# Sample attention in head pairs, in alternating column halves of TensorE

### What is the reference?

```python
def rmsnorm(x, g):
    xf = x.astype(jnp.float32)
    y = xf * lax.rsqrt(jnp.mean(xf * xf, axis=-1, keepdims=True) + EPS)
    return (y * g.astype(jnp.float32)).astype(x.dtype)

def cross_attend(h, k, v, w_q, w_o):            # D_MODEL 1024, 4 heads of 256, 256 memory tokens
    Bn, L, _ = h.shape
    q = (h @ w_q).reshape(Bn, L, N_XHEADS, XHEAD_DIM)
    s = jnp.einsum('blhd,bmhd->bhlm', q, k).astype(jnp.float32) * (XHEAD_DIM ** -0.5)
    p = jax.nn.softmax(s, axis=-1).astype(v.dtype)
    o = jnp.einsum('bhlm,bmhd->blhd', p, v).reshape(Bn, L, D_MODEL)
    return o @ w_o

def run_trunk(x, pool_prev, sconv_prev, cconv_prev, mem_k, mem_v, pos0, P):
    ...
        h = rmsnorm(x, P['norm_mix_g'][l])
        m, npool, nsc, ncc, vn = mixer_block(h, pool_prev[l], sconv_prev[l], cconv_prev[l], pos0, ...)
        x = x + m
        x = x + cross_attend(rmsnorm(x, P['norm_x_g'][l]), mem_k[l], mem_v[l], P['w_xq'][l], P['w_xo'][l])
        x = x + sq_relu_mlp(rmsnorm(x, P['norm_ffn_g'][l]), P['w_ff1'][l], P['w_ff2'][l])
    return rmsnorm(x, P['norm_f_g']), pools, sconvs, cconvs, vs

# reference(): one prompt of 1024 tokens against K and V computed from mem_prompt, and a second trunk run of
# 8 sequences of 8 tokens, each against its own cached K and V (cache_mem_k, cache_mem_v: 8 x 256 x 4 x 256)
    y_prompt, pool_p, sconv_p, cconv_p, _ = run_trunk(x_prompt, zp, zs, zc, mem_k_prompt, mem_v_prompt, 0, P)
    y_sample, pool_s, sconv_s, cconv_s, v_s = run_trunk(x_sample, state_pool, state_sconv, state_cconv,
                                                        cache_mem_k, cache_mem_v, PAST_LEN, P)
```

### Which lines change?

The four heads form two pairs. The even head of a pair writes partitions 0 to 63 of the pair's bank, the odd head partitions 64 to 127, and the matmuls of the two alternate; banks 4 and 5 are used in place of 4 to 7. The softmax, the copies and the scaling work on 128 partitions and two pairs in place of 64 partitions and four heads, and four transposes of 128x128 stand in place of eight of 64 rows, with an output pattern that keeps the order of the blocks.

```diff
--- before.py
+++ after.py
@@ -412,7 +412,7 @@
     v_hi = at("v_hi", [P, MT, D_MODEL], Q[1] + 49152, F32R)
     v_lo = at("v_lo", [P, MT, D_MODEL], Q[1] + 57344, F32R)
     ptm = at("ptm", [P, DEC_B, 2 * HEADS * N_SAMPLE], Q[1] + 49152)
-    p_s = at("p_s", [N_SAMPLE, D_MODEL], Q[1] + 65536)
+    p_s = at("p_s", [P, D_MODEL // 2], Q[1] + 65536)
     pt_hi = [at(f"pt_hi{i}", [P, MT, 512], (o_t + TILE, Q[1])[i], F32R) for i in range(2)]
     pt_lo = [at(f"pt_lo{i}", [P, MT, 512], (o_t + 2 * TILE, Q[1] + 4096)[i], F32R) for i in range(2)]
     qm = [at(f"qm{i}", [P, KT * N_SAMPLE], o_t + TILE + (i // 2) * TILE + (i % 2) * 2048) for i in range(4)]
@@ -540,6 +540,14 @@
         if p in (2, 3):
             return xs_tile(2 * j + 1)[:, HALVES[p - 2]]
         return x_res[:, 2 * j, HALVES[1 if p == 7 else 0]]
+
+    def sample_half(h):
+
+        return slice(N_SAMPLE * (h % 2), N_SAMPLE * (h % 2) + N_SAMPLE)
+
+    def sample_turned(pair, part):
+
+        return PS[:, 3, :].rearrange("p (a h m t) -> p a m h t", a=2, h=2, m=2)[:, pair, part, :, :]
 
     def flat(ap):
         return ap.rearrange("p a b -> p (a b)")
@@ -1634,11 +1642,12 @@
             pe.wait_ge(ks_a, b + 1)
             pe.wait_ge(ks_d, b + 1)
             pe.wait_ge(qm_ready, b + 1)
-            for h in range(HEADS):
+            for pair in range(2):
                 for dt in range(2):
-                    d = 2 * h + dt
-                    mm = mmul(PS[0:N_SAMPLE, 4 + h, 0:N_MEM], qm[b % 4][:, d * N_SAMPLE:(d + 1) * N_SAMPLE],
-                              kt_s[:, b % 2, d, :], start=(b == 0 and dt == 0), stop=(b == 7 and dt == 1))
+                    for h in (2 * pair, 2 * pair + 1):
+                        d = 2 * h + dt
+                        mm = mmul(PS[sample_half(h), 4 + pair, 0:N_MEM], qm[b % 4][:, d * N_SAMPLE:(d + 1) * N_SAMPLE],
+                                  kt_s[:, b % 2, d, :], start=(b == 0 and dt == 0), stop=(b == 7 and dt == 1))
             mm.then_inc(ss_ready, 1)
 
         pe.wait_ge(e_ready, 32)
@@ -1662,28 +1671,30 @@
 
         product_chunk(N_XO, S_XO, 0, mv_hi, mv_lo)
         pe.wait_ge(sm_p, 1)
-        for j in range(2 * HEADS):
-            mm = tr(PS[:, 3, j * N_SAMPLE:(j + 1) * N_SAMPLE], p_s[:, j * P:(j + 1) * P],
-                    ident[0:N_SAMPLE, 0:N_SAMPLE])
+        for pair in range(2):
+            for mt in range(MT):
+                mm = tr(sample_turned(pair, mt), p_s[:, pair * N_MEM + mt * P:pair * N_MEM + mt * P + P], ident[:, :])
         mm.then_inc(sm_t, 1)
         for b in range(DEC_B):
             n = 10 + b
             pe.wait_ge(bulk_in[n % 4], 16 * (n // 4 + 1))
             if b == 0:
                 pe.wait_ge(sm_pt, 1)
-            for h in range(HEADS):
+            for pair in range(2):
                 for mt in range(MT):
-                    j = 2 * h + mt
-                    v0 = mt * D_MODEL + h * HEAD_DIM
-                    mm = mmul(PS[0:N_SAMPLE, 4 + h, 0:HEAD_DIM], ptm[:, b, j * N_SAMPLE:(j + 1) * N_SAMPLE],
-                              kvring[:, n % 4, v0:v0 + HEAD_DIM], start=(b == 0 and mt == 0),
-                              stop=(b == 7 and mt == 1))
+                    for h in (2 * pair, 2 * pair + 1):
+                        j = 2 * h + mt
+                        v0 = mt * D_MODEL + h * HEAD_DIM
+                        mm = mmul(PS[sample_half(h), 4 + pair, 0:HEAD_DIM], ptm[:, b, j * N_SAMPLE:(j + 1) * N_SAMPLE],
+                                  kvring[:, n % 4, v0:v0 + HEAD_DIM], start=(b == 0 and mt == 0),
+                                  stop=(b == 7 and mt == 1))
             mm.then_inc(so_ready, 1)
         product_chunk(N_XO, S_XO, 1, mv_hi, mv_lo)
         pe.wait_ge(so_copied, 1)
-        for kt in range(KT):
-            mm = tr(PS[:, 3, kt * N_SAMPLE:(kt + 1) * N_SAMPLE], p_s[:, kt * P:(kt + 1) * P],
-                    ident[0:N_SAMPLE, 0:N_SAMPLE])
+        for pair in range(2):
+            for dt in range(2):
+                mm = tr(sample_turned(pair, dt), p_s[:, pair * HEAD_DIM + dt * P:pair * HEAD_DIM + dt * P + P],
+                        ident[:, :])
         mm.then_inc(so_t, 1)
 
         pe.wait_ge(so_lo, 1)
@@ -2270,12 +2281,12 @@
                 act.wait_ge(ss_ready, b - 1)
             copy(flat(kt_s[:, b % 2, 0:4, :]), flat(PS[:, 0:2, :])).then_inc(ks_a, 1)
         act.wait_ge(sm_mx, 1)
-        for h in range(HEADS):
-            nc.scalar.activation(p_s[:, h * N_MEM:(h + 1) * N_MEM], PS[0:N_SAMPLE, 4 + h, 0:N_MEM], ACT.Exp,
-                                 bias=sm[0:N_SAMPLE, 20 + h:21 + h], scale=scale,
-                                 accum_out=sm[0:N_SAMPLE, 24 + h:25 + h]).then_inc(sm_e, 1)
+        for pair in range(2):
+            nc.scalar.activation(p_s[:, pair * N_MEM:(pair + 1) * N_MEM], PS[:, 4 + pair, 0:N_MEM], ACT.Exp,
+                                 bias=sm[:, 20 + pair:21 + pair], scale=scale,
+                                 accum_out=sm[:, 24 + pair:25 + pair]).then_inc(sm_e, 1)
         act.wait_ge(so_ready, DEC_B)
-        copy(p_s[:, :].rearrange("p (h d) -> p h d", h=HEADS), PS[0:N_SAMPLE, 4:8, 0:HEAD_DIM]).then_inc(so_copied, 1)
+        copy(p_s[:, :].rearrange("p (h d) -> p h d", h=2), PS[:, 4:6, 0:HEAD_DIM]).then_inc(so_copied, 1)
         act.wait_ge(so_t, 1)
         copy(mv_hi[:, :, SEQ:T], PS[:, 3, :].rearrange("p (k t) -> p k t", k=KT)).then_inc(so_hi, 1)
 
@@ -3145,13 +3156,13 @@
                 masked_query(b)
         dve.wait_ge(ss_ready, DEC_B)
         n64 = N_SAMPLE
-        link(v.tensor_reduce(sm[0:n64, 16:20], PS[0:n64, 4:8, 0:N_MEM], AX_X, ALU.max))
-        v.tensor_scalar(sm[0:n64, 20:24], sm[0:n64, 16:20], -scale, None, ALU.mult).then_inc(sm_mx, 1)
-        dve.wait_ge(sm_e, HEADS)
-        link(v.reciprocal(sm[0:n64, 28:32], sm[0:n64, 24:28]))
-        for h in range(HEADS):
-            ps_h = p_s[:, h * N_MEM:(h + 1) * N_MEM]
-            ins = v.tensor_scalar(ps_h, ps_h, sm[0:n64, 28 + h:29 + h], None, ALU.mult)
+        link(v.tensor_reduce(sm[:, 16:18], PS[:, 4:6, 0:N_MEM], AX_X, ALU.max))
+        v.tensor_scalar(sm[:, 20:22], sm[:, 16:18], -scale, None, ALU.mult).then_inc(sm_mx, 1)
+        dve.wait_ge(sm_e, 2)
+        link(v.reciprocal(sm[:, 28:30], sm[:, 24:26]))
+        for pair in range(2):
+            ps_h = p_s[:, pair * N_MEM:(pair + 1) * N_MEM]
+            ins = v.tensor_scalar(ps_h, ps_h, sm[:, 28 + pair:29 + pair], None, ALU.mult)
         ins.then_inc(sm_p, 1)
         dve.wait_ge(sm_t, 1)
         dve.wait_ge(ptm_zero, 1)
```

### What did one profiled run look like?

One profiled execution on the slowest core, in us unless ns is written; L12 is line 12 of the kernel. 1 busy time (PEld: TensorE's weight loads), 2 busy tenths in 40 slices (PEclk: granted clock), 3 DMA queues, 4 the chain that ended last, 5 costly groups with the idle time before them and its releaser, 6 DMA issues.

```text
span 2211.4 us, 35712 instructions
## 1 busy us (share of the span) xinstructions
PE 2138.4 (97%) x14656; PEld 2073.8 (94%) x14656; DVE 1388.8 (63%) x1643; ACT 681.2 (31%) x1091; POOL 802.8 (36%) x580
## 2 busy tenths in 40 slices
PE   6999999999999999999999989998999999999997
PEld 5998899999999999999999976898999999899997
DVE  5558899688433434467563452369878886865763
ACT  5331222034333333001121361124333333333334
POOL 3014100013444444344554410255544444544541
PEclk9999999999999999999999999999999999999999
DMA  7522342213333335554411314322434438644322
GB/s 234 154 76 86 110 137 79 61 50 113 95 118 97 101 119 200 170 179 130 148 39 48 115 58 150 109 84 84 163 119 160 141 123 313 223 156 150 122 71 82
DMA packets 230385, 274.63 MB, mean 124 GB/s; under 512 B 9689, under 2 KB 182745, under 8 KB 228168
## 3 DMA queue, kind: packets, MB, share of 16 engines
q1 hardware_dynamic: 214134, 248.79, 34.7%
q10 hardware_dynamic: 15841, 23.66, 3.0%
q0 software_dynamic: 256, 0.01, 0.0%
HBM read 196.40 MB, written 76.49 MB: 123 GB/s over the span
## 4 chain that ended last, share of the span: by engine, by line
PE 85%; DVE 9%; ACT 2%; DMA 2%; issue 1%; ACTq 0%; SPq 0%; POOL 0%; DVEq 0%
PE PS L1259 34%; PE PS L1538 14%; PE PS L1730 14%; PE PS L1785 13%; PE PS L1678 1%; PE PS L1640 1%; DVE slots_d L2564 1%; PE PS L1611 1%; PE PS L1328 1%; DVE opnd L3168 1%; PE PS L1290 1%; PE PS L1653 1%; DVE w_lo L2587 1%; PE PS L1376 1%; PE PS L1596 0%
## 5 line engine op out<-in xcount | busy, mean ns | idle before, releaser
L1730 PE MATMUL PS<-opnd,slot 128*128 128x272 f32 x2688 | 340.1, 288 | 6.2 <-DVE opnd L3168 3.1
L1730 PEld LDWEIGHTS PS<-opnd,slot 128*128 128x128 f32 x2688 | 338.1, 188 | 8.0 <-DVE opnd L3168 3.8
L1785 PE MATMUL PS<-opnd,slot 128*128 128x272 f32 x2640 | 335.8, 289 | 6.3 <-DVE opnd L3168 4.2
L1785 PEld LDWEIGHTS PS<-opnd,slot 128*128 128x128 f32 x2640 | 334.0, 189 | 7.1 <-DVE opnd L3168 4.7
L1109 POOL TENSOR_TENSOR slot<-raw_A,slot 128x512 fp32r<-128x512 f32 x160 | 239.3, 1502 | 243.6 <-ACT slot L1815 243.1
L1074 POOL TENSOR_TENSOR w_hi<-w_raw,ones 128x512 fp32r<-128x512 f32 x86 | 110.9, 1290 | 345.6 <-PE PS L1259 227.3
L1538 PE MATMUL PS<-g_opnd,g_slot 128*128 128x272 f32 x1536 | 196.3, 288 | 3.7 <-DVE g_opnd L2800 3.4
L1538 PEld LDWEIGHTS PS<-g_opnd,g_slot 128*128 128x128 f32 x1536 | 194.1, 188 | 4.2 <-issue 4.2
L1259 PE MATMUL PS<-h_hi,w_hi 128*128 128x364 f32 x744 | 168.2, 335 | 5.5 <-DVE w_lo L2587 5.2
L1259 PE MATMUL PS<-h_lo,w_hi 128*128 128x364 f32 x744 | 164.8, 330 | 0.0
L1259 PE MATMUL PS<-h_hi,w_lo 128*128 128x364 f32 x744 | 164.8, 330 | 0.0
(11 more groups left out here) (378 smaller groups left out, 3956.7 us busy)
## 6 DMA issues: line engine op xcount, KB each, us to landing
hid_scratch<-stage SPq DMA_DIRECT2D x16, 1904.0 KB, 6.6
opnd<-hid_scratch SPq DMA_DIRECT2D x56, 544.0 KB, 6.0
tmp<-hid_scratch SPq DMA_DIRECT2D x32, 544.0 KB, 3.9
w_raw<-in_w_in SPq DMA_DIRECT2D x32, 512.0 KB, 4.1
g_raw_A<-in_w_in SPq DMA_DIRECT2D x64, 256.0 KB, 4.7
raw_A<-in_w_ff SPq DMA_DIRECT2D x64, 256.0 KB, 3.1
raw_A<-in_w_ff SPq DMA_DIRECT2D x32, 512.0 KB, 4.9
branch_scratch<-oring ACTq DMA_DIRECT2D x16, 544.0 KB, 2.7
```

Of the source, the lines that this page charges most:

```text
L1730: mm = mmul(product_of(u, p)[:, c, :], w, x[:, HC * c:HC * c + HC], start=(j == 0 and e == 0), stop=(j == PAIRS - 1 and e == 2))
L1785: mm = mmul(product2_of(t)[:, c, :], w, x[:, part, HC * c:HC * c + HC], start=(j == 0 and e == 0), stop=(j == 2 * PAIRS - 1 and e == 2))
```

### How fast was the old version?

| | before |
|---|---|
| median of 3 runs | 2210.13 us (2210.08 to 2210.75) |
| the profiled execution's own time | 2213.11 us |
| its span in the profile | 2211.4 us |
| TensorE matmuls busy | 2138.4 us (97%) |
| TensorE weight loads busy | 2073.8 us (94%) |
| VectorE busy | 1388.8 us (63%) |
| ScalarE busy | 681.2 us (31%) |
| GpSimd busy | 802.8 us (36%) |
| chain that ended last, share of TensorE | 85% |
| mean granted clock of TensorE | 0.993 |

### What was expected?

TensorE was taken as the bound of the stage. Gains of 14.4 + 13.6 + 1.7 + 0.3 + 1.0 = 31.0 us, some 4 us given back for imperfect overlap, left 27 us: 2183 us, range 2174 to 2208.

### What happened to the run time?

The edit saved 1.2% of the run time.

| | before | after |
|---|---|---|
| median, us | 2210.11 | 2183.53 |
| ratio, 95% interval | | 0.988 (0.9866 to 0.9893) |
| the profiled execution's own time, us | 2213.11 | 2182.45 |
| its span, us | 2211.4 | 2180.7 |
| TensorE matmuls busy, us | 2138.4 | 2108.5 |

The kernel is 26.6 us faster.

What follows compares the result with a forecast made beforehand.

Steps and rivals of the forecast that it cites:

- blanket allowance: Score and value matmuls: pairs that overlap imperfectly give back some 4 us of the summed gain.
- Scores: Score matmuls: 128 take 28.8 us, about 14.4 with neighbours in opposite halves running together, 14.4 us less.
- Values: Value matmuls: 30.28 us would become about 15.1, but their loads make them end near 16.7, 13.6 us less.
- floor: Value stage: four late loads, the first landing near 6.9 us, the last near 14.7; values end near 16.7 us.
- Softmax: Between scores and values: exponentials and reduction roughly halve, TensorE's 1.73 us idle vanishes behind the chunk of products.
- transposes: Transposes of the stage: four in place of eight save 0.3 us.
- Clock: Value stage: its low clock (mean 0.92) may shorten too, counted as 1 us less.
- no overlap: Score and value matmuls: halves don't overlap, only 2 to 4 us gained, about 2207 us; chance of same 0.12.
- exposed weight loads: Score and value matmuls: 137 ns loads no longer hide, 35 us less 3, near 2242 us; chance of slower 0.11.

Runs made afterwards that it cites:

- blocks of eight: Kernel after, but within a sequence the even heads' eight matmuls come first, then the odd heads' eight; 2195.26 us against 2209.17 us, ratio 0.9944.
- the packed layout without halves: Kernel after, with the odd heads on partitions 0 to 63 too; 2208.13 us against 2207.61 us, ratio 1.0001.

### Why was the prediction right, and which of its terms were off?

The forecast was 27 us faster, 2183 us; measured were 26.6 us, 2183.53 us, ratio 0.988 (0.9866 to 0.9893). The mechanism was right; that the total came so close is luck in part, as a blanket allowance of 4 us made up for other terms that fell short. The main cause is the one it named: two fp32 matmuls of 64 output columns, in opposite halves of the array, run at once. With all of the change in place but every matmul in the same half, the kernel took 2208.13 us against 2207.61 us before; with the heads only alternating between banks, 2209.14 against 2209.17 us. So neither the packed layout nor the order gives anything that can be measured, and the halves give all of it.

- Scores (the products with the keys): forecast 14.4 us less; measured 13.7 (40.03 to 26.35 us for the stage). Sixteen fell from 3.60 to 1.88 us, a factor of 1.91, near the full two. The Trainium skill, "TensorE: Matmul & The Clock Gate", Part 3 on packing small matmuls, gives 2.38 times for three column tiles of 32; with two tiles of 64 this trace shows 1.91 of 2, nearer to its ideal.
- Values: forecast 13.6 us less, by a floor of 16.7 us from the loads; measured 11.0 less, 19.32 us. The mechanism was right: only four of the eight megabytes fit ahead in the ring, and with the last four loads cut to 64 KB the stage took 14.03 us and the kernel 2178.05 us. The floor was mis-sized. The forecast let the first of the four late loads land 6.9 us after the stage began (its slot free at 1.9, 5.0 us for the load) and the others 2.6 us apart, the last at 14.7; they landed at 8.3, 12.2, 14.8 and 17.4 us (1369.06 - 1351.69). About 1.4 us of the 2.7 are the clock: the stage began at 1.2 GHz, so the first slots came free late, and in a kernel of nearly the same code that began at full clock the first load landed at 6.9 us, as forecast, and the last at 16.0. The other 1.3 us fit two loads that the forecast left out: two 512 KB pieces of the output projection's weights are fetched in the same stretch, and some 0.65 MB of them had gone over the full DMA engines when the last value landed. That is an estimated 1.6 us at the 410 GB/s of this trace; no run moves these loads away. Two kernels of nearly the same code that began at full clock (one with another order of the pairs, one with a wait for GpSimd that no work beside the softmax lay behind) took 18.1 and 17.9 us for the stage.
- Softmax: forecast 1.7 us of idle TensorE gone and 0.3 us of transposes. The transposes gave their part (0.88 to 0.67 us ahead of the values, 0.66 to 0.45 behind them), but 1.20 of the 1.73 us of idle time stayed, so from the last score to the first value matmul the time fell only from 8.10 to 7.37 us. The reduction and the exponentials did shrink (1.22 to 0.69 us, 1.93 to 1.03 us). But the step for the negated maximum grew from 0.22 to 0.75 us, and two scalings took 2.54 us where four had taken 2.17. In the kernel after, each of these steps ends within 0.2 us of a GpSimd operation beside it, and the step for the maximum ended 1.47 us after the start of the reduction both before and after, whatever the reduction had saved. That GpSimd holds VectorE up fits this but isn't shown: a wait meant to move GpSimd's work away missed it, and the cause stays open.
- Clock: forecast 1 us back. It can't be counted as a gain of the change. The low stretch behind the softmax gap is no fixed cost: with nearly the same gap it appeared in some executions and not in others (30.28 us of value matmuls in the profile before, 27.81 us with the clock full, in the kernel that only alternated the banks). In the profile after it came again behind the wait for the DMA, which it did in two of the four executions with such a wait.
- Allowance: 4 us were taken off for pairs that overlap imperfectly. They overlap almost perfectly (3.60 to 1.88 us for sixteen); what that allowance really paid for was the shortfall of the values (2.6 us), of the softmax and the transposes (1.1: 2.0 forecast, 0.7 + 0.2 measured), of the scores (0.7) and of the clock (1.0). Those are 5.4 us against 4, which is why the four stretches of the profile sum to 25.6 and not 27 us; the medians differ by 26.6.

Neither other outcome that was named, no overlap at 2207 us or exposed weight loads at 2242 us, happened: the weight loads still take 137 ns each and hide behind the matmuls as before, since 16 score matmuls, eight pairs, take 1.88 us.

### What carries over to other kernels?

Where a stream of TensorE work fills at most 64 output columns, let neighbours write opposite halves of the partitions: in fp32, with outputs of 64x256, such streams ran 1.91 to 1.98 times as fast, and the order need not alternate strictly (even, even, odd, odd took 1.93 us for 16, blocks of eight 2.79 us). Ask next what feeds the stage: a ring of four slots that had hidden its loads when TensorE took 3.8 us for a megabyte was the limit when it took 1.8 us, with the DMA landing one every 2.6 us. Count every load that is in flight in that stretch, not only those of the stage. Halving the elements of a short chain of small steps gave only 0.5 of the 1.7 us counted on here; before counting on such a gain, look at what runs beside each step and when it ends.

### What did the runs show of the hardware?

- Matmuls for one half overtook waiting matmuls for the other half: with eight matmuls for one half followed by eight for the other, 16 took 2.79 us. A stream on one half starts a matmul every 0.216 us, so that is 13 steps, where starts in program order need at least 15. The Trainium skill, "TensorE: Matmul & The Clock Gate", Part 3, says of row and column tiles that matmuls start and end strictly in program order; this run differs, and the measurement decides.
- Ahead of the value stage lie 4.2 us in which TensorE was busy for 1.15 to 1.68 us. The granted clock fell to 1.2 GHz towards the end of this gap or just behind it in three of the eight profiled executions (before, after, and the packed layout without halves) and stayed at 2.4 GHz in the other five.
- A VectorE operation on 128x2 elements took 0.75 to 0.81 us where its 64x4 form had taken 0.22 us; in each case it ended within 0.05 us of the end of the GpSimd operation beside it. Whether that is the cause is open.
- Four loads of 1 MB, issued about 1.7 us apart with two of 512 KB behind them, filled the DMA engines at some 410 GB/s; the values took 4.9 to 8.8 us each to land and the weights 9.9 to 10.7, where the same weight loads took 4.5 us with the four cut to 64 KB.
